# Tile 0 taken alone through the output projection, the norm's factor moved to the scores, and an eighth ring place up to slot 224

## The edit

Half 0 no longer runs its output projection for both tiles first. The four `wout` pieces of tile 0 come first (one of tile 1 between them), then tile 0 alone is transposed, goes through the queries and keys of head 0 with 128 columns instead of 256, and through `best` and `look`; the rest of tile 1 follows in and behind that. For half 0 VectorE multiplies x by the norm's gain right after each `wout` piece; the transposes read this, and the factor 1/rms of each token is put on the scores by ScalarE. The sum of squares moves from ScalarE to VectorE, and h2 itself is scaled afterwards. Scores are made one group ahead instead of two. The free half of h2 (tiles 2 and 3) serves as an eighth ring place for slots up to 223; from slot 224 to 255 there are 7 places as before, and 11 from slot 256 on. Places are handed out least recently used first.

```diff
-RING = 7
-WIDER = 11
+PLACES = 12
+TILE_HELD = 7
+HELD_UNTIL = 224
...
-    steps += side + att + br[2] + br[0] + end
-    steps.append(("open", 0))
-    steps += turns + scores(0, 0) + [("best", 0, 0)] + scores(0, 1) + [("look", 0, 0)] + scores(0, 2)
+    steps += side + att + br[2] + br[0]
+    steps += [("wout", 0, 0, 0), ("wout", 0, 1, 0), ("wout", 0, 0, 1), ("wout", 0, 2, 0), ("wout", 0, 3, 0)]
+    steps += [("open", 0), ("turn", 0, 0, 0), ("turn", 0, 0, 1), ("query", 0, 0, 0, 0), ("ffn", 0, 0), ("query", 0, 0, 1, 0), ("keys", 0, 0, 0)]
+    steps += [("best", 0, 0), ("wout", 0, 1, 1), ("look", 0, 0), ("wout", 0, 2, 1), ("wout", 0, 3, 1)]
+    steps += [("turn", 0, 1, 0), ("turn", 0, 1, 1), ("query", 0, 0, 0, 1), ("ffn", 0, 1), ("query", 0, 0, 1, 1), ("keys", 0, 0, 1)]
+    steps += scores(0, 1)
...
-    first = [topk(0, g) + (scores(0, g + 2) if g + 2 < QH else []) for g in range(1, QH)]
+    first = []
+    for g in range(1, QH):
+        new = scores(0, g + 1) if g + 1 < QH else []
+        first.append([("best", 0, g)] + new[:1] + [("look", 0, g)] + new[1:])
...
+def places_of_slots():
+    taken, spots = {}, []
+    for g in range(NT * SLOTS):
+        open_now = list(range(RING)) + ([TILE_HELD] if g < HELD_UNTIL else [])
+        open_now += list(range(TILE_HELD + 1, PLACES)) if g >= WIDE_FROM else []
+        place = min(open_now, key=lambda p: (taken[p] if p in taken else -1, p))
+        taken[place] = g
+        spots.append(place)
+    return spots
...
         rows_at = [ring[:, i, :] for i in range(RING)]
+        rows_at += [h2[:, TPH:NT, :].rearrange("p t n -> p (t n)")]
...
# VectorE, half 0
+                        ve.tensor_tensor(h2[:, t, cols], x2[:, t, cols], g_ffn[:, cols], ALU.mult).then_inc(xg_done, 1)
...
+                    ve.tensor_tensor_reduce(acc[:, :], x2[:, t, :], x2[:, t, :], 1.0, 0.0, ALU.mult, ALU.add,
+                                            tiny[:, 8 + t:9 + t]).then_inc(ssum, 1)
...
+                    ve.tensor_scalar(h2[:, t, :], h2[:, t, :], tiny[:, 12 + t:13 + t], None, ALU.mult).then_inc(h2_done, 1)
...
# ScalarE, half 0
+                                last = af(score[:, t, hp * NK:hp * NK + NK], bank[:, i * P:i * P + P], ACT.Copy,
+                                          scale=tiny[:, 12 + t:13 + t])
...
# VectorE, norm of half 1
+                            dve.wait_ge(used, 1 + n_pe(held[-1] + 1))
```

More of the change, by code:

```diff
@@ L47 @@
 WCOL = 16
-SECOND = (7, 8, 9, 10, 4, 5, 6, 0, 1, 2, 3)
 QH = 8
@@ L52 @@
 SHARE = {"best": 2.5, "look": 2.5, "conv": 2.6, "mq": 2.6, "branch": 3.2, "logits": 2.8, "norm_att": 0.0, "values": 2.8, "hg": 3.4, "turn_p": 2.8, "hg_mul": 0.0,
-         "wout": 2.6, "ffn": 2.0, "turn": 1.5, "query": 2.6, "keys": 1.0}
+         "wout": 2.6, "ffn": 2.0, "turn": 0.75, "query": 2.6, "keys": 1.0}
 GROUP_SLOTS = (9, 10)
@@ L109, in tail @@
         return [("wout", f, b, t) for b in range(4) for t in range(TPH)] + [("ffn", f)], \
-            [("turn", f, t) for t in range(TPH)]
+            [("turn", f, t, g) for t in range(TPH) for g in range(2)]
     def scores(f, g):
@@ L126, in plan @@
             steps.append(side.pop(0))
-    end, turns = tail(0)
-    steps += side + att + br[2] + br[0] + end
-    steps.append(("open", 0))
-    steps += turns + scores(0, 0) + [("best", 0, 0)] + scores(0, 1) + [("look", 0, 0)] + scores(0, 2)
+    steps += side + att + br[2] + br[0]
[4 more added lines that the diff above has]
+    steps += scores(0, 1)
     def mixed(main, other, every):
@@ L256, in chunks_of @@
         return [("B", step)]
-    if k in ("turn", "keys"):
-        return [("A", (*step, g)) for g in range(2)]
+    if k == "turn":
+        return [("A", step)]
+    if k == "keys":
+        return [("A", (*step, c)) for c in range(2)]
     return []
@@ L348, in build @@
         tiny = sb("tiny", [P, 32])
-        acts = sb("acts", [P, 3, WIDER])
-        diag = sb("diag", [P, WIDER, P])
+        acts = sb("acts", [P, 3, PLACES])
+        diag = sb("diag", [P, PLACES, P])
         wgts = sb("wgts", [P, WCOL])
@@ L419, in build @@
         gd_done, ge_done, idx_done, gate_done = sem("gd_done"), sem("ge_done"), sem("idx_done"), sem("gate_done")
-        landed = [sem(f"landed{i}") for i in range(WIDER)]
+        landed = [sem(f"landed{i}") for i in range(PLACES)]
         dot, gel, wgt, dia, used = sem("dot"), sem("gel"), sem("wgt"), sem("dia"), sem("used")
@@ L424, in build @@
         th_done = sem("th_done")
+        xg_done, ssum, rs_done = sem("xg_done"), sem("ssum"), sem("rs_done")
         top1_done, lb_diff = sem("top1_done"), sem("lb_diff")
@@ L443, in wblock, with scaled_blocks, tiles_of, keys_key @@
             return W[:, b % WSLOTS, 0:kc * WCOLS].rearrange("p (k n) -> p k n", k=kc)
+        first_wouts = [s[2:] for s in steps if s[:2] == ("wout", 0)]
+        def scaled_blocks(t, g):
+            return 1 + max(first_wouts.index((b, t)) for b in (2 * g, 2 * g + 1))
+        def tiles_of(step):
+            split = len(step) == {"query": 5, "keys": 4}[step[0]]
+            return (step[-1],) if split else tuple(range(TPH))
+        def keys_key(f, b, t, c):
+            return ("keys", f, b, t, c) if (f, b) == (0, 0) else ("keys", f, b, c)
         def window(f):
@@ L454, in build @@
         rows_at = [ring[:, i, :] for i in range(RING)]
+        rows_at += [h2[:, TPH:NT, :].rearrange("p t n -> p (t n)")]
         rows_at += [hT[:, 4 * i:4 * i + 4, :].rearrange("p k t -> p (k t)") for i in range(2)]
         rows_at += [oT[:, :, :].rearrange("p h t -> p (h t)"), mem_kv[:, :]]
+        spots = places_of_slots()
         def spot(g):
-            return g % RING if g < WIDE_FROM else SECOND[(g - WIDE_FROM) % WIDER]
+            return spots[g]
         def land_count(g):
@@ L476, in wait_free @@
                 engine.wait_ge(used, 1 + n_pe(held[-1] + 1))
-            elif g < RING:
+            elif spot(g) <= TILE_HELD:
                 engine.wait_ge(used, 1)
@@ L728, in _ @@
                 elif kind == "turn":
[L729 to L740, removed]
+                    _, f, t, g = step
                     r, key = pieces[0]
                     bank = open_piece(r, key)
-                    project(r, key, bank[:, 0:HALF], lambda k: w[:, k, c * P:c * P + P], lambda k: merged[:, k, :])
+                    if f == 0:
+                        pe.wait_ge(xg_done, scaled_blocks(t, g))
+                    else:
+                        pe.wait_ge(h2_done, TPH * f + t + 1)
+                    for k in range(4):
+                        last = nc.tensor.transpose(bank[:, k * P:k * P + P],
+                                                   h2[:, TPH * f + t, (4 * g + k) * P:(4 * g + k + 1) * P], ident)
+                    last.then_inc(A_full, 1)
+                elif kind == "query":
+                    f, b, c = step[1:4]
+                    tiles = tiles_of(step)
+                    w = need_weights(step, 0)
+                    pe.wait_ge(A_free, n_of("A", ("turn", f, tiles[-1], 1)))
+                    r, key = pieces[0]
+                    bank = open_piece(r, key)
+                    t0, n = tiles[0] * P, len(tiles) * P
+                    project(r, key, bank[:, 0:n], lambda k: w[:, k, c * P:c * P + P], lambda k: merged[:, k, t0:t0 + n])
                 elif kind == "keys":
-                    _, f, b = step
+                    f, b = step[1:3]
+                    tiles = tiles_of(step)
                     pe.wait_ge(late_in, 48)
@@ L749, in _ @@
                         bank = open_piece(r, key)
-                        pe.wait_ge(A_free, n_of("A", ("query", f, b, c)))
-                        for t in range(TPH):
-                            last = mm(bank[:, t * P:t * P + P], qpT[:, c, t * P:t * P + P], keys[:, hp * NK:hp * NK + NK],
+                        pe.wait_ge(A_free, n_of("A", ("query", f, b, c, *step[3:])))
+                        for i, t in enumerate(tiles):
+                            last = mm(bank[:, i * P:i * P + P], qpT[:, c, t * P:t * P + P], keys[:, hp * NK:hp * NK + NK],
                                       start=True, stop=True)
@@ L950, in _ @@
                     af(gsb[:, c, :], bank[:, 0:HALF], ACT.Sqrt, scale=4.0 / P, bias=eps4[:, :]).then_inc(A_free, 1)
+                elif kind == "ffn" and step[1] == 0:
+                    t = step[2]
+                    act.wait_ge(ssum, t + 1)
+                    af(tiny[:, 10 + t:11 + t], tiny[:, 8 + t:9 + t], ACT.Sqrt, scale=1.0 / D,
+                       bias=eps[:, :]).then_inc(ssq_done, 1)
                 elif kind == "ffn":
@@ L958, in _ @@
                 elif kind == "turn":
[L959 to L963, removed]
+                    _, f, t, g = step
+                    bank = turn_in(*pieces[0])
+                    af(merged[:, 4 * g:4 * g + 4, t * P:t * P + P], bank[:, :].rearrange("p (k t) -> p k t", k=4),
+                       ACT.Copy).then_inc(A_free, 1)
                 elif kind == "query":
-                    _, f, b, c = step
```

(45 more changed lines are left out.)

## What the kernel has to compute

```python
h = rms_norm(x, norm_mix_g)
x = x + token_mixers(h, ...)              # ends in merged @ w_out
h = rms_norm(x, norm_ffn_g)
q = (h @ w_q).reshape(T, 8, 2, 128)       # 8 heads, 2 half keys
s = einsum('thpd,hpkd->thpk', q, sub_keys)     # 2 x 128 scores a head
top_s, top_i = top_k(s, 16)               # then the best 16 of the pair sums
best_s, best_pos = top_k(cand_s, 16)
gate = softmax(best_s)
act = gelu(einsum('td,thkd->thk', h, u[idx]))
x = x + einsum('thk,thkd->td', gate * act, v[idx])
y = rms_norm(x, final_norm_g)
```

## Where the time went without the edit

| what | value |
|---|---|
| median of 3 runs | 1950.78 us (1950.66 to 1953.7) |
| profiled execution, its own time | 1949.06 us |
| its span | 1947.2 us |
| mean granted TensorE clock | 0.959 |
| PE / DVE / ACT / POOL busy | 1673.5 (86%) / 1177.8 (60%) / 713.2 (37%) / 572.2 us (29%) |
| moved by DMA | 644.57 MB, mean 331 GB/s |
| of this by the expert slots | 536.90 MB |

### Its profile

The page is one execution under the profiler, slowest core; times in us unless marked ns, Lnnn a source line. Parts: engine busy times, 40 slices in busy tenths (PEclk is TensorE's granted clock), DMA queues, the critical chain, the costliest instruction groups (busy, mean ns, idle before and its releaser), DMA issues. The chain is left out here.

```text
span 1947.2 us, 18421 instructions
## 1 busy us (share of the span) xinstructions
PE 1673.5 (86%) x5504; PEld 1015.6 (52%) x5504; DVE 1177.8 (60%) x3014; ACT 713.2 (37%) x1963; POOL 572.2 (29%) x516
## 2 busy tenths in 40 slices
PE   7999989998899898876789998769998886877786
PEld 5548878787555454434457666435553332322222
DVE  2003543311677888877766665777878998445454
ACT  2113223301344444445432222334454555333333
POOL 0000000000243444333444232334444453543331
PEclk9999999999999999998899998889999889999999
DMA  5321213244899999998999999999999999999997
GB/s 204 132 87 66 97 65 111 95 168 156 328 404 421 402 413 414 422 374 314 413 377 420 420 419 422 414 381 416 421 421 405 413 421 400 420 421 422 421 422 300
DMA packets 92947, 644.57 MB, mean 331 GB/s; under 512 B 10288, under 2 KB 11440, under 8 KB 16944
## 3 DMA queue, kind: packets, MB, share of 16 engines
q0 software_dynamic: 73728, 536.90, 67.2%
q1 hardware_dynamic: 18544, 104.39, 14.0%
q10 hardware_dynamic: 576, 2.10, 0.3%
HBM read 641.26 MB, written 2.10 MB: 330 GB/s over the span
## 5 line engine op out<-in xcount | busy, mean ns | idle before, releaser
L571 PE MATMUL wide<-arena,diag 128*128 128x512 f32 x1412 | 698.9, 636 | 186.2 <-ACT diag L797 184.6
L536 POOL DMA_INDIRECT arena<-in_uv,arena x417 | 473.8, 1136 | 1203.4 <-PE wide L571 530.1
L1029 DVE CUSTOM_DVE_ANT_0 arena<-arena 128x1024 f32<-128x1024 f32 x417 | 498.6, 1221 | 190.5 <-DMA arena<-in_uv,arena 189.1
L571 PEld LDWEIGHTS wide<-arena,diag 128*128 128x128 f32 x1412 | 270.8, 200 | 550.7 <-ACT diag L797 298.0
L559 PE MATMUL bank<-hT,W 128*128 128x256 f32 (+2 forms) x1600 | 405.2, 409 | 5.4 <-ACT ys L901 4.5
L559 PEld LDWEIGHTS bank<-hT,W 128*128 128x128 f32 x1600 | 307.7, 193 | 110.1 <-issue 74.8
L794 ACT ACTIVATE acts<-acts 128x1 f32<-128x1 f32 x448 | 89.7, 200 | 483.0 <-DVE acts L1029 482.8
L797 ACT ACTIVATE diag<-diag,acts 128x128 f32<-128x128 f32 x448 | 180.0, 402 | 42.0 <-ACT acts L794 0.7
L788 ACT ACTIVATE diag<-cst,arena 128x128 f32<-128x128 f32 x448 | 173.3, 387 | 0.4
L559 PE MATMUL bank<-mx,W 128*128 128x256 f32 x512 | 115.2, 379 | 0.7 <-ACT mx L962 0.7
L559 PEld LDWEIGHTS bank<-mx,W 128*128 128x128 f32 x512 | 97.0, 190 | 24.9 <-issue 13.2
(11 more groups left out here) (173 smaller groups left out, 1497.1 us busy)
## 6 DMA issues: line engine op xcount, KB each, us to landing
W<-in_w_in SPq DMA_DIRECT2D x52, 1024.0 KB, 4.9
W<-in_w_pq SPq DMA_DIRECT2D x16, 1024.0 KB, 8.1
W<-in_w_br SPq DMA_DIRECT2D x24, 512.0 KB, 6.4
W<-in_w_out SPq DMA_DIRECT2D x8, 1024.0 KB, 9.0
arena<-in_uv,arena POOLq DMA_INDIRECT x417, 12.5
W<-in_w_kv SPq DMA_DIRECT2D x4, 1024.0 KB, 13.3
hT<-in_xT SPq DMA_DIRECT2D x4, 512.0 KB, 9.5
arena<-in_x SPq DMA_DIRECT2D x4, 512.0 KB, 9.8
```

The lines of the kernel that those rows point to most:

```text
L536: pool.indirect_dma_start(rows_at[spot(g)], None, a["uv"], bass.IndirectOffsetOnAxis(ap=idx[:, t, k:k + 1], axis=0))\
L571: last = mm(wide[:, 512 * c:512 * c + 512], diag[:, s, :], rows_at[s][:, D + 512 * c:D + 512 * c + 512], start=first, stop=False, skip_gro ...
L1029: ve.tensor_tensor_reduce(rows_at[s][:, 0:D], rows_at[s][:, 0:D], h2[:, t, :], 1.0, 0.0, ALU.mult, ALU.add, acts[:, 0, s:s + 1]).then_inc( ...
```

## Expected

The prediction took DMA to bound the kernel from the first gather on. It took 7.5 us for the start and 8 us for the ring from 1950.8 us, giving 1935 us, with a range of 1921 to 1949.

## Timing with the edit

The kernel needs nearly the same time, 0.49% less.

The change takes the kernel from 1950.66 us (1949.28 to 1953.7, 5 runs) to 1941.87 us (1939.19 to 1944.57, 5 runs): a ratio of 0.9951, 95% interval 0.994 to 0.9962; the medians differ by 8.8 us. The profiled execution took 1944.57 us, the slowest of its five, with a span of 1942.8 us.

What follows compares the result with a forecast made beforehand.

Steps and rivals of the forecast that it cites:

- What bounds the kernel: From the first expert gather at 499.41 us to the end: bound by DMA, with 420 GB/s from 580 us.
- When the first gather goes out: Before the first gather: 10.4 us less projection, about 5 norm, about 3 scores; gather near 480 us, 19 us earlier.
- What the start is worth: Around the first gather: 15 us of idle DMA filled, 7.5 us back for about three later query blocks, net 7.5 us.
- the start's term: Around the first gather: the earlier start's share of the forecast gain, net 7.5 us at the end.
- What the ring is worth: From 850 to 950 us: an eighth place covers 2.5 us more per product wait, recovering half of 16 us, 8 us.
- The danger named: TensorE behind the start, busy 37 of 40 us: products lag, indices come late, about 1958 us; chance of slower 0.09.

## Afterwards

### Why the prediction was right, and where it was not

**The outcome and its cause.** The forecast was 1935 us with 1921 to 1949; 1941.87 us was measured. Direction and range hold; the gain is 8.8 us instead of 15.8 us. Both parts of the change were run alone. The main cause of the gain is the eighth ring place: on top of the early start it is worth 0.0040 of the time, 7.8 us (ratio 0.9991 without it, 0.9951 with it; by the two intervals about 3 us uncertain), and alone in the old kernel 5.3 us (0.9973, 0.996 to 0.9986). The early start alone gives 1.8 us (0.9991, 0.9979 to 1.0003), which is not clear of nothing, and 4.3 us on top of the place (0.9951 against 0.9973, about 3 us uncertain). The intervals of the two parts alone just overlap, so that the place gives more than the start is likely and not certain.

**What bounds the kernel.** The prediction said that from the first gather on the transfers set the end. For the last 650 us this is so: from 1290 to 1900 us every kernel here moved 417 or 418 GB/s at a DMA share of 1.01. The Trainium skill, "Perfetto Trace Analysis", Roofline, puts the ceiling of a core that runs alone at about 435 GB/s, that of its 16 DMA engines. The trace agrees: full slices of the page, 48.6 us each, stood at 419 to 422 GB/s. Ahead of 1290 us it is so only in part. There gathers also wait for places and for indices, and both come by the order of the engines.

**When the first gather goes out.** Said: near 480 us, 19 us earlier. Measured: 480.19 us, 19.2 us earlier. The three projection pieces that no longer stand ahead gave the 10.4 us that were said. The way from the last piece to the top-16 went from 18.1 to 7.7 us, 10.4 us less where 8 were said; how much of it is the norm and how much the narrower scores was not taken apart. The top-16 began 20.0 us earlier and took 0.7 us longer up to the first gather, and the pieces began 0.8 us later.

**What the start is worth: the step that failed.** Said: 15 us of idle transfer time filled, 7.5 us given back by weight blocks that load later, net 7.5 us at the end. The lead of a kernel is what it has moved more than the kernel before up to a moment, in us at 418 GB/s. At 500 us the lead was 11.0 us, more than was said: from 480 to 500 us the transfers rose from 106 to 387 GB/s, worth 13.4 us, and from 450 to 480 us they fell from 141 to 107 GB/s, which gave back 2.4 us. Three blocks had been counted as moved behind the first gather; it was two: of the eight query blocks, six were issued ahead of the first gather in the kernel before and four in the changed one. But the prediction took the lead at the start as the lead at the end. A start ahead of the consumers can only fill the ring. Eight gathers of 1 MB went out in about 10 us, and the ninth waited 15.05 us for TensorE's first product, which began at 501.41 us, 6.5 us earlier than before and not 19. With 7 places the lead of 11.0 us was 8.4 us at 520 us, 4.7 us at 790 us and gone at 870 us; the gathers 127 to 137 went out within 0.3 us of their times in the kernel before. So in this part the order of the engines sets when slots go out; which of their chains does was not tried. Delaying the first gather by 9.3 us cost only 4.3 us, and the ninth gather went out no later. Moving TensorE's first product forward, ahead of the next head's scores, shortened the wait to 5.28 us, put one of 16.11 us four gathers later, and gained nothing. So the start's term was mis-sized at 7.5 us; it is 1.8 us without the place and 4.3 us with it.

**What the ring is worth.** Said: half of the 16 us lost between 850 and 950 us, 8 us, since one more place would cover 2.5 us more of each wait for TensorE's products. The size came out (7.8 us on top of the start, 5.3 us alone), but by luck, as the gain is not where it was counted. Between 850 and 950 us the changed kernel and the kernel before both moved 354 GB/s, and the place alone in the old kernel 345. What the place alone brought was 419 instead of 411 GB/s between 520 and 790 us. It also kept what the early start had won: against the change with 7 places, whose lead was gone at 870 us, it has 8.3 us there, and 354 against 334 GB/s between 850 and 950 us (one profile each). With the place for tile 0 alone the ratio was 0.997. Leaving it out for tile 1 in this way cost 0.0019, about 0.0016 uncertain, and the stretch from 870 to 1010 us fell from 367 to 350 GB/s. With the place for tile 1 alone the ratio was 0.998, against 0.9991 with none; this difference is within the noise.

**What the prediction had left out.** It counted only GpSimd's waits for TensorE's products, 48.0 us between 840 and 1000 us. In the same trace GpSimd also waited 40.1 us there for places whose slots VectorE sums. After the change the first were 43.0 us and the second 44.0 us, and one wait of 7.9 us for an index had come to them: 88.1 us had become 94.9 us. The longest wait that had been counted on, 7.1 us at slot 127, did go (0.78 us), but the next slot then waited 7.94 us for its index from VectorE's top-16, and the transfers fell to 209 GB/s from 848 to 856 us. Slot 256 waited 11.2 us for its index as it had before (11.3 us). For these two no free place was missing, so one more would not have helped; no run moved the indices forward. The lead of the change fell from 12.2 to 8.3 us over the first stretch (790 to 870 us) and from 8.7 to 6.7 us over the second (1230 to 1290 us).

**The danger named.** TensorE's narrower queries were to make products lag, for 1958 us, a figure that the prediction did not add up from terms. Its busy time over the span rose from 1673.5 to 1674.6 us, and its first product came 6.5 us earlier: the narrow queries cost it nothing that counts.

### What to carry to other kernels

An earlier start of a stream of transfers is not yet an earlier end. Ahead of the first consumer it can gain no more than its buffers hold, and later the order of the engines can take the lead back; look up when the first buffer is released, before and after, and follow the bytes moved from there to the end. Buffer depth and an early start are priced together, since the depth decides how much of the lead survives the next uneven stretch. And a wait for a free buffer says where a dip is, not that one more buffer would fill it: check what the next wait behind it would be, here an index.

### What the runs showed of the hardware

TensorE ran its first two expert products of the changed kernel at half clock. It had stood still for 3.01 us, and eight 128x512 float32 matmuls took 6.77 us, 846 ns each; in the kernel before, at granted clock 1.00, the first four took 1.99 us, 498 ns each. The stretches of the changed kernel around it:

```profile
497.00:501.00 4.00, 1.28 (x9) 0.92 (x7) 1.80 (x11) 3.45 (x9) 0.00 (x0) 0.98 1.01 426
501.00:505.00 4.00, 3.59 (x5) 1.53 (x6) 3.51 (x28) 1.43 (x5) 0.00 (x0) 0.50 1.02 426
505.00:508.00 3.00, 3.00 (x5) 1.23 (x4) 3.00 (x6) 1.31 (x5) 1.65 (x1) 0.56 1.02 418
508.00:512.00 4.00, 4.00 (x19) 3.34 (x18) 3.93 (x9) 0.52 (x3) 0.95 (x1) 1.00 1.01 422
```

The granted clock was 0.50 from 501 to 505 us, the 1.2 GHz level, after a stretch in which TensorE was busy for 1.28 of 4 us, and 1.00 again from 508 us. The Trainium skill, "TensorE: Matmul & The Clock Gate", What's actually happening, says that the clock is gated to one of two states by how busy the array has been of late; this trace agrees. The kernel before had its half-clock stretch too, only later: a pause of 2.77 us ahead of its first product left the clock at 1.00, and after one of 5.19 us it stood at 0.50 from 518 to 522 us, and the next eight such matmuls took 6.58 us. So a pause is no sure sign; the granted clock has to be read.

It is the ring's first release that falls into the slow stretch: the first place came free some 4 us after the first product began, and GpSimd's wait of 15.05 us has part of this in it. In the kernel that makes four products ahead of the next head's scores, the first ones ran at granted clock 1.00, and the first place came free 2.15 us after the first product began. So the slow clock's part is about 2 us, an estimate from these two traces.
